# One 8 MB transfer per expert for w_mlp1 in place of two of 4 MB

## The diff under test

SyncE waits for `l_full` alone and then fetches both halves of w_mlp1 with one transfer of 8 MB into the two neighbouring slots, 64 KB adjoining per partition; TensorE has one wait for it, ahead of the lower half. In memory w_mlp1 is laid out as one row of 64 KB per partition. Experts 0 and 1 are still loaded in halves, now with rows of 32 KB out of 64 KB, both counted on the first slot's semaphore, so that the awaited counts of that semaphore rise by 16.

```diff
--- before.py
+++ after.py
@@ -360,7 +360,13 @@
 
             def load_w1(e, s, upper):
 
-                sp.dma_start(slot_rows(s), w1[e, upper]).then_inc(slot_full[s], 16)
+                sp.dma_start(slot_rows(s), w1[e, 0][:, upper * PIECE:(upper + 1) * PIECE]
+                             ).then_inc(slot_full[s - upper], 16)
+
+            def load_whole_w1(e, s):
+
+                sp.dma_start(W[:, s:s + 2].rearrange("p s k n -> p (s k n)"), w1[e, 0]
+                             ).then_inc(slot_full[s], 16)
 
             def load_w2(e, half):
 
@@ -371,10 +377,8 @@
             def load(e, half, value):
 
                 s = 3 * half
-                sp.wait_ge(lower_read, value)
-                load_w1(e, s, 0)
                 sp.wait_ge(l_full, value)
-                load_w1(e, s + 1, 1)
+                load_whole_w1(e, s)
                 sp.wait_ge(res_full, value)
                 load_w2(e, half)
 
@@ -1322,7 +1326,7 @@
                 if done is not None:
                     last.then_inc(done, 1)
 
-            def expert_block(base, full, full_rest):
+            def expert_block(base, full, full_w2, full_rest):
 
                 prev = pe.snap(blk)
                 this = pe.snap(prev + 1)
@@ -1337,7 +1341,6 @@
                 pe.wait_ge(actT_ready, prev)
                 add_bias(bank_l, 2)
                 half_layer(bank_l, lower, D, xgT, 0, False, lower_read)
-                pe.wait_ge(slot_full[base + 1], full)
                 half_layer(bank_g, upper, 0, xgT, 1, False, g_full)
 
                 pe.wait_ge(sel_ready, following)
@@ -1357,7 +1360,7 @@
                 turn(bank_l, lbuf, aturn_full)
                 pe.wait_ge(actT_ready, this)
                 pe.wait_ge(xgT_ready, following)
-                pe.wait_ge(slot_full[base + 2], full)
+                pe.wait_ge(slot_full[base + 2], full_w2)
                 half_layer(bank_y, W[:, base + 2, 0:4], 0, actT, 0, True, None)
                 pe.wait_ge(w2_rest_full[base // 3], full_rest)
                 half_layer(bank_y, W[:, base + 2, 4:8], 0, actT, 1, True, res_full)
@@ -1378,10 +1381,11 @@
                     n = pe.value_load(nblk[0:1, bass.ds(2 * i + half, 1)], min_val=1,
                                       max_val=MAX_BLOCKS)
                     first = FRONT_PIECES // FRONT_SLOTS + 1 if half == 0 else 1
-                    full = pe.snap(16 * i + 16 * first)
+                    full = pe.snap(16 * i + 16 * first + 16)
+                    full_w2 = pe.snap(16 * i + 16 * first)
                     full_rest = pe.snap(16 * i + 16)
                     with pe.Fori(0, n) as _c:
-                        expert_block(3 * half, full, full_rest)
+                        expert_block(3 * half, full, full_w2, full_rest)
 
             turns(0)
             pe.wait_ge(order_ready, 1)
@@ -1413,7 +1417,7 @@
     for name in _INS:
         a = np.asarray(inputs[name])
         if name in ("w_mlp1", "w_mlp2"):
-            a = by_partition(a, 2)
+            a = by_partition(a, {"w_mlp1": 1, "w_mlp2": 2}[name])
         a = np.ascontiguousarray(a)
         arrays[name] = a
         t[name] = nc.dram_tensor(name, a.shape, F32, kind="ExternalInput").ap()
```

## What the kernel has to compute

```python
def expert_block(args):          # 32 experts, top 4 per token
    xb, e = args
    hb = xb @ w1[e] + b1[e]      # w1[e]: 1024 x 2048 float32, 8 MB
    g, lin = hb[:, :1024], hb[:, 1024:]
    g = jnp.minimum(g, 7.0)
    lin = jnp.clip(lin, -7.0, 7.0)
    act = g * jax.nn.sigmoid(1.702 * g) * (lin + 1.0)
    return act @ w2[e] + b2[e]   # w2[e]: 1024 x 1024 float32, 4 MB
...
ys = ys * slot_w[:, None]
out = jax.ops.segment_sum(ys, slot_tok, num_segments=T + 1)[:T]
```

## Where the time went without the edit

| | |
|---|---|
| time, median of 3 runs | 1182.5 us (1182.46 to 1183.32) |
| the profiled execution: its own time | 1180.4 us |
| its span in the profile | 1178.7 us |
| TensorE matmul busy | 970.1 us (82%) |
| read from memory | 458.48 MB, 391 GB/s over the span |
| mean granted TensorE clock | 0.94 |

### Profiler output for the unedited kernel

How to read it: one execution, slowest core, us unless ns; L and a number is a source line. 1 busy time by engine, 2 the same in 40 slices (tenths; PEclk the granted TensorE clock), 3 DMA queues, 4 the chain that set the end, 5 groups by cost and what they waited for, 6 DMA issues and landing times.

```text
span 1178.7 us, 31584 instructions
## 1 busy us (share of the span) xinstructions
PE 970.1 (82%) x13385; PEld 593.8 (50%) x13386; DVE 157.3 (13%) x356; ACT 166.9 (14%) x433; POOL 98.1 (8%) x311
## 2 busy tenths in 40 slices
PE   3799999969797869665969699998789978789984
PEld 1577877455453535332535355554445544445542
DVE  0024013361010101000101011111011101011102
ACT  2115120221010101000101011111111111011101
POOL 0000000010010101000101011110101110001100
PEclk9999999959988989878989899999999989899998
DMA  8977585689999999999999996999999999999996
GB/s 310 391 260 283 210 349 205 283 352 410 428 429 429 433 430 431 430 430 432 430 431 429 430 433 285 427 427 437 433 429 427 427 437 433 429 427 427 439 430 269
DMA packets 38414, 461.46 MB, mean 391 GB/s; under 512 B 4141, under 2 KB 6998, under 8 KB 21750
## 3 DMA queue, kind: packets, MB, share of 16 engines
q1 hardware_dynamic: 35564, 457.84, 92.3%
q10 hardware_dynamic: 2826, 3.27, 0.8%
HBM read 458.48 MB, written 2.62 MB: 391 GB/s over the span
## 4 chain that ended last, share of the span: by engine, by line
PE 54%; DMA 38%; ACT 2%; issue 2%; another core or an unknown queue 1%; DVE 1%; SPq 1%; ACTq 0%; POOL 0%; POOLq 0%; DVEq 0%
DMA weight_slots<-w_mlp 33%; PE banks L1320 28%; PE banks L1099 7%; DMA weight_slots<-parked 3%; PE banks L1290 3%; DMA weight_slots<-w_in 3%; PE banks L1311 2%; PE banks L1298 2%; PE banks L1218 2%; PE banks L1230 2%; PE banks L1062 1%; PE banks L1138 1%; PE banks L1305 1%; ACT work_sb L718 1%
## 5 line engine op out<-in xcount | busy, mean ns | idle before, releaser
L1320 PE MATMUL banks<-weight_slots,work_sb 128*32 128x256 f32 x9408 | 577.5, 394 | 77.1 <-DMA weight_slots<-w_mlp 50.0
L1320 PEld LDWEIGHTS banks<-weight_slots,work_sb 128*32 128x32 f32 x9408 | 311.8, 114 | 304.8 <-DMA weight_slots<-w_mlp 58.6
L1311 PE MATMUL banks<-b1q,bsel 128*32 128x256 f32 x784 | 67.8, 420 | 79.8 <-DMA weight_slots<-w_mlp 72.7
L1006 DVE TENSOR_SCALAR work_sb<-banks 128x256 f32<-128x256 f32 x49 | 20.8, 425 | 701.1 <-PE banks L1320 701.1
L488 POOL TENSOR_TENSOR gsel<-sel,gates 128x128 f32<-128x128 f32 x98 | 37.2, 400 | 731.9 <-PE banks L1353 731.6
L1099 PE MATMUL banks<-weight_slots 128*128 128x256 f32 x400 | 87.7, 380 | 2.2 <-DMA weight_slots<-w_in 2.2
L710 ACT ACTIVATE work_sb<-work_sb 128x256 f32<-128x256 f32 x49 | 20.4, 416 | 466.3 <-DVE work_sb L1006 466.3
L1099 PEld LDWEIGHTS banks<-weight_slots 128*128 128x128 f32 x400 | 75.6, 190 | 14.1 <-DMA weight_slots<-w_in 2.5
L1311 PEld LDWEIGHTS banks<-b1q,bsel 128*32 128x32 f32 x784 | 23.8, 117 | 108.1 <-DMA weight_slots<-w_mlp 79.0
L1290 PE MATMUL banks<-h,sel 128*32 128x256 f32 x800 | 57.3, 406 | 2.6 <-POOL sel L482 2.6
L1298 PE MATMUL banks<-work_sb,gm 32*128 32x256 f32 x800 | 57.3, 400 | 0.6 <-ACT work_sb L721 0.6
(11 more groups left out here) (189 smaller groups left out, 478.1 us busy)
## 6 DMA issues: line engine op xcount, KB each, us to landing
weight_slots<-w_mlp SPq DMA_DIRECT2D x64, 4096.0 KB, 36.3
weight_slots<-w_mlp SPq DMA_DIRECT2D x64, 2048.0 KB, 39.5
weight_slots<-w_mod SPq DMA_DIRECT2D x4, 4096.0 KB, 17.3
weight_slots<-w_mod SPq DMA_DIRECT2D x4, 2048.0 KB, 19.7
weight_slots<-w_in SPq DMA_DIRECT2D x2, 4096.0 KB, 22.4
weight_slots<-w_in SPq DMA_DIRECT2D x2, 2048.0 KB, 32.1
weight_slots<-w_out SPq DMA_DIRECT2D x1, 4096.0 KB, 21.1
weight_slots<-w_in SPq DMA_DIRECT2D x1, 3072.0 KB, 17.0
```

Of the source, the lines that this page charges most:

```text
L1006: v.tensor_scalar(gbuf, bank_g, LIMIT, None, ALU.min).then_inc(g_ready, 1)
L1311: mm(bank[part[q], :], bsel[:, bias_row + q // 2, :], b1q[:, (q % 2) * QW:(q % 2 + 1) * QW], start=True, stop=False)
L1320: last = mm(bank[part[q], :], turned[:, at:at + BLK], w[:, k % 4, c:c + QW], start=(begins and k == 0), stop=(k == KT - 1))
```

## On the chip

The edit cost 2.1% of the run time.

The changed kernel takes 1207.67 us (median of 4 runs, 1206.74 to 1208.24) against 1182.48 us: 25.2 us more, ratio 1.0212 (95% interval 1.0194 to 1.0229). The profiled execution took 1207.21 us, with a span of 1205.5 us against 1178.7 us, 26.8 us more.

The account below looks back on a forecast made before the run. The prediction took the DMA queue to bound the expert stage; delays at four refills and the tail sum to +25.8 us, less about 2 us for longer rows, giving 1206 us, range 1196 to 1212.

Parts of the forecast that it names:

- An unbroken queue sets the pace: Expert stage: the unbroken DMA queue brings an expert's 12 MB in about 29.2 us; at most refills both delays vanish.
- The first refill: Refill issued at 272.7 us, where the queue is just short of work: the later issue adds 4.2 us.
- The refill behind the expert of four blocks: Refill at 722.46 us, queue already empty for about 10 us: 4.2 + 4.2, say +8.2 us.
- the two forecast delays of 4.2: Refill waits for both halves' reads, 4.2 us later; first block waits for all 8 MB, 4.2 us net.
- Two later refills, at 892 and 1068 us: Refills at 892.33 and 1068.25 us: slacks of about 4.4 and 3.9 us eaten by 9.1; +4.7 and +4.2 us.
- The tail: After the last w_mlp1 lands at 1153.4 us: the cold lower half adds 4.5 us.
- Rows of 64 KB: Weight transfers: rows of 64 KB instead of 32 KB may return about 2 us.
- The strongest way to the other side: w_mlp1's 625 us of streaming 5% shorter: 31 us outweigh 26, about 1177 us; chance of faster by over 0.2% 0.04.

## Review

### Why the prediction was right

The main cause of the 25 us is that the queue of weights, the limit of the expert stage, runs dry for longer, and that its last bytes are followed by more work. Two delays do it: a refill of w_mlp1's slots is issued only when both halves have been read, and an expert's first block starts only when all 8 MB have landed. With both delays but two transfers of 4 MB the kernel took 27.9 us more than before; with the later refill alone 8.7, with the wait for the whole of w_mlp1 alone 11.5. Below, the delays are counted between landings of an expert's whole w_mlp1, as differences to the kernel before.

1. *An unbroken queue sets the pace, 29.2 us an expert, and delays vanish in it.* Right. Over twelve experts in a row both delays together, with transfers of 4 MB, left the stretch at 350.73 us against 350.69.

2. *The first refill comes 4.2 us later.* Right in kind, somewhat small: the stretch around it, from the last loads of expert 1 to the landing of expert 3's w_mlp1, grew by 5.0 us, and by 4.5 in a second execution. The refill moved from 272.69 to 277.88, 5.2 us; the block ahead of it ran 0.9 us slower, before any change could act on it, with more of its matmuls at the lower granted clock (0.86 in 270 to 275 us instead of 1.00). With the same late issue and two transfers the stretch grew by 4.2 and 4.7 us, so part of the 5.0 is a difference between executions.

3. *The refill behind the expert of four blocks costs 8.2 us.* It cost 9.4, and 8.7 in a second execution of the same kernel; 0.3 of rhythm gained on the way hides in either. Alone the late refill cost 4.0 and the wait 4.7 there. Behind the landing before it the refill came 9.3 us later (13.3 less 4.0), where the two forecast delays of 4.2 make 8.4, taken as 8.2. The undersized term is the delay of an expert's first block behind the landing of w_mlp1: 4.2 us were forecast, but the first w_mlp2 matmuls came 13.5 us behind it instead of 8.55, 4.95 us. Most of the difference is in the first group on the lower half, which now ran 4.3 us (680.06 to 684.33) at a granted clock of 0.50, the lower level of 1.2 GHz, where it had taken 3.5 us (666.39 to 669.89) at 0.61 in the kernel before.

4. *Two later refills, at 892 and 1068 us, are issued some 4 us before it would be too late (slacks of 4.4 and 3.9 us), are delayed by 9.1, and cost 4.7 and 4.2 us.* They cost 4.4 and 4.7, and 4.4 and 4.5 in a second execution. The step is right, its numbers are right partly by luck. Its count, six steps of 29.2 us from 724 less 3 of latency, leaves 3.9 and 3.4 us; the 9.1 is more than its own two delays of 4.2; and 9.1 less 3.9 is 5.2, not 4.2. The refills were in fact issued 9.7 us later behind the landing before them (915.35 - 816.10 = 99.25 us instead of 892.33 - 802.79 = 89.54, and 99.84 instead of 90.14). With 0.5 us of faster rhythm added to the cost, that leaves slacks of 4.9 and 4.5 us. This was the step that a sum of parts would have missed: each delay alone cost 0.0 to 1.0 us at these places, both together 4.7 and 5.4 us with the smaller transfers. That is 10.1 - 1.7 = 8.4 us in the profiled executions, and accounts for the 7.7 us by which, in the medians, both exceed the sum of the parts.

5. *The tail costs 4.5 us.* It cost 4.4, and 4.5 in a second execution; with transfers of 4 MB the wait for the whole cost 5.1 here alone and 4.1 with the late refill. TensorE sat idle for 12.9 us ahead of its last expert's block; the matmuls with w_mlp2 began at 1188.90, 13.1 us behind the landing of w_mlp1 at 1175.80, where they had begun 8.7 us behind it (1153.41 to 1162.08).

6. *Rows of 64 KB return 2 us.* No working stood behind the 2, so that it fits is luck. The large transfer with these rows returns 0.08 us for each of 30 experts, 2.5 us by the landings, and 2.9 us between the medians of the two kernels that differ only in this (1210.23 and 1207.36 us). Whether the longer rows or the single transfer return it, no run separates. The strongest way to the other side, a stream 5% faster, needed over ten times as much: 0.08 of 19.4 us for 8 MB is 0.4%. The Trainium skill, "DMA: Bandwidth & Descriptors", section "Bandwidth", advises transfers of 1 MiB and more; with 4 MB at 431 GB/s this kernel had that behind it, and the small gain agrees with it.

Together: 5.0 + 9.4 + 4.4 + 4.7 + 4.4 - 1.0 = 26.9 us in the traces (25.6 in the second execution), 25.2 us in the medians, 24 forecast. The granted clock, which fell from 0.94 to 0.91, is mostly a companion of the idling and not the main cause: the kernel with only the wait for the whole ran at 0.914 and was 13.5 us faster than the changed one. It has a small share in the delay itself. An estimate from the groups of a later block, where a bias and a lower-half group take 2.16 us (688.14 to 690.30): the two groups on the lower half would take 4.3 us at full clock throughout, against a measured delay of 4.95, so that some 0.6 us of it is the clock's.

The Trainium skill, "DMA: Bandwidth & Descriptors", section "Why a DMA increments its semaphore by 16 and not by 1", says that each engine's increment lands only after that engine's data, and that only the full 16 mean that all is there. What the traces show of it is the whole only: two transfers, each with its own semaphore, let TensorE start at 666.39 on the first 4 MB and at 676.11 on the second, and the one transfer, awaited in full, gives a single start, at 680.06. No run here reads a count in between.

### What to carry to other kernels

A transfer joined from two gives up both the early start on its first part and the early refill of its first buffer; weigh that against what the second transfer and the shorter rows cost, here 0.08 us in 29.2. List for every refill its slack, the time from its issue to the moment when the queue would run dry: a delay costs nothing under the slack and its full excess above, so two delays that cost next to nothing at a refill when alone (0.0 to 1.0 us here) can cost there together (4.7 and 5.4 us). At the last use there is no slack at all.

### What the runs showed of the hardware

With rows of 64 KB the recorded rate in windows of 10 us swings far more than the spacing of the landings: here are three neighbouring windows of the changed kernel, with an unbroken queue (the last three numbers of a row are the granted clock, the DMA share and the rate in GB/s).

```profile
980.00:990.00 10.00, 2.77 (x52) 1.48 (x44) 0.00 (x0) 0.37 (x1) 0.42 (x2) 0.74 1.17 505
990.00:1000.00 10.00, 4.23 (x56) 2.18 (x60) 0.00 (x0) 0.00 (x0) 0.00 (x0) 0.58 0.81 347
1000.00:1010.00 10.00, 9.38 (x166) 5.37 (x162) 1.70 (x4) 1.70 (x5) 0.99 (x3) 1.00 1.16 498
```

The kernel before stays between 401 and 457 GB/s in such windows of an unbroken queue. Values over 500 next to 347 don't mean a stalling queue, since the landings of this kernel keep their spacing of 29.15 us an expert; a rate in a short window should be read with the landings beside it.

From the issue of the 8 MB at 735.72 us into an empty queue to the first matmul on it at 757.87 us pass 22.15 us. At 431 GB/s, the rate of two 4 MB pieces in 19.44 us before, the bytes take 19.4 of them, which leaves, as an estimate, 2.7 us for the start and the landing. The Trainium skill, "DMA: Bandwidth & Descriptors", section "Anatomy of one DMA — SWDGE (gpsimd) path", tells of a fixed cost of about 2 us, mostly the receipt behind the last byte, for another issue path than this one; the order of size agrees.
